# Memory keys and values projected inside the routers, with smaller reorderings of gates, layer norm and differential norm

## The diff under test

1. The raw rows of the memory are loaded earlier, into two places: once the context rows have been turned, and at the start of the short-convolution layer. TensorE turns them there (16 transposes each, one in the even layer, one in the short-convolution layer), and they are not normalised in place. ScalarE sums the squares of a row once; the root scales the rows when the projection is read out.
2. The chunk of the memory's projection weights stands before each expert stage's first chunk in the ring. Its 16 matmuls are placed between the router's steps, in groups of 3, 1, 3, 5, 1 and 3. In the third block the turns, the norms and the projections are gone.
3. The branch gates are 1/(1+exp(-g)) in place of a sigmoid, and the two SiLUs move behind the attention.
4. In the even layer 9 convolution taps and 7 conditioning chunks (3 before) come ahead of the attention, and the layer norm runs in its steps 8 to 12 instead of 11 to 17.
5. The differential norm's squares are taken on GpSimd as each head ends, and its gain is multiplied in with the root. The turns tagged dq, past and future use 4 banks instead of 2.

```diff
-ADA_FIRST = 3
+ADA_FIRST = 7
 ORDER3 = ((4, 0, 1, 2, 3), (0, 1, 2, 4, 3))
-MEMKV1_AFTER = 7
+MEM_K1_AT = 4
...
+    whole("memkv0", A["w_mem_kv_3"][0], 0, 8, 0, 512)
     moe(0)
     sc = A["sc_w_in_2"][0]
     for i in range(8):
         chunk(f"sc{i}", 8, 384, *[(P * j, rows_of(sc, 0, 8, 1024 * j + P * i, 1024 * j + P * i + P)) for j in range(3)])
     for i in range(2):
         whole(f"sc_out{i}", A["sc_w_out_2"][0], 0, 8, 512 * i, 512 * i + 512)
+    whole("memkv1", A["w_mem_kv_3"][1], 0, 8, 0, 512)
...
-        IN_FOUR_BANKS = ("h1", "hmoe0", "hmoe1", "ha0", "ha1", "hf0", "hf1", "hctx", "hm0", "hm1", "y", "m", "mix0", "mix1")
+        IN_FOUR_BANKS = ("h1", "hmoe0", "hmoe1", "ha0", "ha1", "hf0", "hf1", "hctx", "hm0", "hm1", "y", "m", "mix0", "mix1", "dq", "past", "future")
         def turn_bank(tag, pair_no):
-            return 4 + pair_no if tag in IN_FOUR_BANKS else 6 + pair_no % 2
+            return 4 + pair_no % 4 if tag in IN_FOUR_BANKS else 6 + pair_no % 2
...
+            waits(a, (dve_s, "in6.free1"), (act_s, "in6.free0"))
+            g = p1[:, :, GB:GB + 24]
+            a.activation(g, g, ACT.Exp, scale=-1.0).then_inc(*act_s.signals("gates b exp"))
             copy_acc("in3", in_dst[3], [0])
             turn_evac("qb", qb_items, 0)
             turn_evac("qa", qa_items, 0)
             copy_acc("in7", in_dst[7], [0])
+            attention_act("b1", units1, also=beside_act, scores=TWO)
             waits(a, (dve_s, "in7.free1"), (act_s, "in7.free0"))
-            g = p1[:, :, GB:GB + 24]
-            a.activation(g, g, ACT.Sigmoid).then_inc(*act_s.signals("gates b"))
             for z in (ZA, ZB):
                 v = p1[:, :, z:z + 512]
                 a.activation(v, v, ACT.Silu).then_inc(*act_s.signals(f"silu{z}"))
-            attention_act("b1", units1, also=beside_act, scores=TWO)
             gm_act(3, 1)
...
+            v.wait_ge(*act_s.after("gates b exp"))
+            g = p1[:, :, GB:GB + 24]
+            v.tensor_scalar(g, g, 1.0, None, ALU.add).then_inc(*dve_s.signals())
+            v.wait_ge(*dve_s.latest())
+            v.reciprocal(g, g).then_inc(*dve_s.signals("gates b"))
             turn_evac("qb", qb_items, 1)
             turn_evac("qa", qa_items, 1)
             copy_acc("in7", in_dst[7], [1])
-            v.wait_ge(*act_s.after("gates b"))
+            v.wait_ge(*dve_s.after("gates b"))
...
+        mem_raw = [view(2560, 2, D), view(6656, 2, D)]
+        hmT = [view(4608, 8, S), view(9984, 8, S)]
+        mkv = [view(13320 + 1024 * l, 2, 512) for l in range(2)]
+        mem_root = stats[:, 108:110]
+        hm_items = [feature_items(mem_raw[l], hmT[l], 8, scale=lambda k, l=l: col("mem_norm_3", 8 * l + k)) for l in range(2)]
...
-        ADA_COLUMNS = 10
+        ADA_COLUMNS = 6
+        TAPS_BEFORE = 9
...
+            loaded2(t_, "mem")
+            turn_pe("hm0", hm_items[0])
...
-                elif step == LN_AT + 3:
+                elif step == LN_AT + 2:
...
-                elif step == LN_AT + 6:
+                elif step == LN_AT + 4:
...
+            turn_evac("hm0", hm_items[0], 0)
+            for t in range(2):
+                a.activation(view(12920, 2, D)[:, t, :], mem_raw[0][:, t, :], ACT.Square, accum_out=stats[:, 104 + t:105 + t])\
+                    .then_inc(*act_s.signals(*(["nmem.ss"] if t else [])))
...
-            turn_evac("o2", o_items, 0)
             a.wait_ge(*dve_s.after("ln y"))
             for k in range(4):
                 a.activation(catT[:, 4 + k, :], cv[:, k, :], ACT.Silu, bias=col("ev_ln_b_2", k), scale=col("ev_ln_g_2", k))\
                     .then_inc(*act_s.signals(*(["ln silu"] if k == 3 else [])))
-        LN_AT = 11
+            turn_evac("o2", o_items, 0)
+        LN_AT = 8
+        TAPS_AT = [TAPS_BEFORE + n for n in (0, 3, 6, 9, 12, 15, 18, 20, 22)]
...
+            conv31(range(TAPS_BEFORE), [2, 3])
             turn_evac("kx", kx_items, 1)
             turn_evac("qx", qx_items, 1)
             mean = s_buf[:, 0, 0:S]
             def conv_and_norm(step):
+                if step == ADA_COLUMNS + 1:
+                    ada_columns_dve(1)
                 if step < LN_AT:
-                    conv31(range(3 * step, min(3 * step + 3, CONF_K)), [2, 3])
-                elif step == LN_AT:
-                    ada_columns_dve(1)
+                    conv31(range(TAPS_AT[step], TAPS_AT[step + 1]), [2, 3])
...
+        def load_mem(l):
+            nc.gpsimd.dma_start(mem_raw[l], A["mem_3"][0].rearrange("(t p) d -> p t d", p=P)).then_inc(s_side2["mem"], 16)
         def even_pool():
             g = nc.gpsimd
+            waits(g, (pe_s, "hctx.T3"))
+            load_mem(0)
             norm_pool("n2")
             head_norm_pool("ev_k_g", 2, tiles=4)
...
+            rstd_pool("nmem", stats[:, 104:106], stats[:, 106:108], mem_root, D, by=act_s)
...
+            waits(g, (pe_s, f"memkv{l}.acc1"))
...
+            mem_kv_act(l, 0)
             for p in (0, 2):
                 a.wait_ge(*pe_s.after(f"{tag}.xs now{p}"))
                 for k in (2 * p, 2 * p + 1):
                     a.activation(xsT[:, k, 0:CUT], now_bank(k), ACT.Identity, bias=shift_col(l, 3, k), scale=scale_col(l, 2, k))\
                         .then_inc(*act_s.signals(*([f"{tag}.now{p}"] if k % 2 else [])))
+            mem_kv_act(l, 1)
...
+        def mem_kv_act(l, t):
+            a = nc.scalar
+            waits(a, (pool_s, "nmem.rstd"), (pe_s, f"memkv{l}.acc{t}"))
+            a.activation(mkv[l][:, t, :], bank[2 - logits_bank(l) + t][:, :], ACT.Copy, scale=mem_root[:, t:t + 1]).then_inc(*act_s.signals(f"memkv{l}.free{t}"))
         def moe_pe(l):
             t_ = nc.tensor
             tag = f"moe{l}"
+            mem_order = (range(8), (1, 3, 5, 6, 0, 2, 4, 7))
+            mem_steps = itertools.product(range(2), range(8))
+            def mem_kv(n):
+                name, b = f"memkv{l}", 2 - logits_bank(l)
+                for t, i in itertools.islice(mem_steps, n):
+                    if i == 0:
+                        claim(b + t)
+                    if (t, i) == (0, 0):
+                        await_chunk(t_, name)
+                        waits(t_, *turned(f"hm{l}", hm_items[l]))
+                    k = mem_order[t][i]
+                    ins = t_.matmul(bank[b + t][:, :], hmT[l][:, k, P * t:P * t + P], slot(name)[:, k, :], start=(i == 0), stop=(i == 7))
+                    if i == 7:
+                        ins.then_inc(*pe_s.signals(f"{name}.acc{t}", *([f"used {name}"] if t else [])))
+                        lend(b + t, (act_s, f"{name}.free{t}"))
             waits(t_, (act_s, f"{tag}.e2"))
             router_pe(l, 0, range(4, 8))
+            mem_kv(3)
...
+            mem_kv(1)
             waits(t_, (act_s, f"{tag}.e3"))
             router_pe(l, 1, range(4, 6))
             waits(t_, (dve_s, f"{tag}.e4"))
             router_pe(l, 1, range(6, 8)).then_inc(*pe_s.signals(f"{tag}.logits"))
             lend(logits_bank(l), (dve_s, f"{tag}.scaled"))
+            mem_kv(3)
             claim(4, 5, 6, 7)
             t_.wait_ge(*dve_s.after(f"{tag}.aff"))
             for t in range(2):
                 ins = t_.transpose(bank[5][0:N_EXPERTS, P * t:P * t + P], aff[:, t, :], ident)
             ins.then_inc(*pe_s.signals(f"{tag}.affT"))
+            mem_kv(5)
             t_.wait_ge(*dve_s.after(f"{tag}.chosenT"))
             for t in range(2):
                 ins = t_.transpose(bank[4][:, N_EXPERTS * t:N_EXPERTS * t + N_EXPERTS], affT[0][:, P * t:P * t + P],
             t_.matmul(bank[5][:, N_EXPERTS:2 * N_EXPERTS], constant("before"), chosen[:, 1, :], start=True, stop=False, skip_group_check=True)
             t_.matmul(bank[5][:, N_EXPERTS:2 * N_EXPERTS], ones128, chosen[:, 0, :], start=False, stop=True, skip_group_check=True)\
                 .then_inc(*pe_s.signals(f"{tag}.place"))
+            mem_kv(1)
             for t in range(2):
                 waits(t_, (dve_s, f"{tag}.onehot{t}"), (act_s, f"{tag}.xn{t}"))
                 for k in range(8):
                     ins = t_.matmul(now_bank(k), xn[:, t, P * k:P * k + P], onehot_g[:, t, 0:CUT], start=(t == 0 and k % 2 == 0), stop=(t == 1), skip_group_check=True)
                     if t and k % 2:
                         ins.then_inc(*pe_s.signals(f"{tag}.xs now{k // 2}"))
-            claim(0, 1, 2, 3)
+            mem_kv(3)
             for p in range(4):
                 t_.wait_ge(*(act_s, dve_s)[p % 2].after(f"{tag}.now{p}"))
             first = chunks[f"{tag}_0g0"][0]
                     ins.then_inc(moe_used, 1)
                 t_.wait_ge(moe_scc, done + 1)
                 t_.wait_ge(moe_yc, done + 1)
+                if opens:
+                    claim(0, 1, 2, 3)
...
+                if i == 2:
+                    loaded2(t_, "mem", 2)
+                    turn_pe("hm1", hm_items[1])
...
-                if (l, i) == (0, MEMKV1_AFTER - 1):
-                    turn_pe("hm1", hm_items[1], before=[(dve_s, "nm1.xn1")])
```

(99 more changed lines are left out.)

7 lines of the change are left out of this document (removed).

## The program it belongs to

```python
def memory_cross_attention(q, mem, mem_norm_g, w_kv, qk_norm_g):
    kv = rms_norm_3(mem, mem_norm_g) @ w_kv          # (256, 1024) @ (1024, 512), once for each third-block layer
    k, v = jnp.split(kv, 2, axis=-1)
    k = rms_norm_3(k per head, qk_norm_g[1])
    ...
# first block:   g = jax.nn.sigmoid(branch_gate); y_b = o_b * jax.nn.silu(z_b)
# even layer:    g = depthwise_conv(g, conv_w) + conv_b       (31 taps, 512 channels)
#                g = jax.nn.silu(layer_norm(g, ln_g, ln_b))
# experts:       gates, idx = lax.top_k(softmax(h @ w_r).T, 32); then gate, up and down of each of 16 experts
# differential:  o = rms_norm_3(o, out_norm_g) * (1.0 - lam_init)   (6 heads of 128)
```

## Baseline

| what | value |
|---|---|
| median of 3 runs | 2405.91 us (2403.75 to 2406.43) |
| the profiled execution | 2401.21 us, span 2399.4 us |
| busy: TensorE, VectorE, ScalarE, GpSimd | 1980.5, 615.2, 282.5, 129.3 us |
| HBM read | 632.15 MB, 264 GB/s over the span |
| 600 to 1000 us and 1200 to 1600 us (experts) | DMA share about 1.0 at 424 to 426 GB/s |
| 1746 to 2399 us | TensorE busy 97% and more in most slices, DMA share 0.3 to 0.4 |
| 1723 to 1746 us (memory attention and differential norm) | TensorE busy 14.5 us, granted clock 0.78 |

### One profiled run, no edit

The page is one execution under the profiler, slowest core; times in us unless marked ns, Lnnn a source line. Parts: engine busy times, 40 slices in busy tenths (PEclk is TensorE's granted clock), DMA queues, the critical chain, the costliest instruction groups (busy, mean ns, idle before and its releaser), DMA issues.

```text
span 2399.4 us, 30222 instructions
## 1 busy us (share of the span) xinstructions
PE 1980.5 (83%) x12597; PEld 1167.2 (49%) x12597; DVE 615.2 (26%) x1725; ACT 282.5 (12%) x712; POOL 129.3 (5%) x167
## 2 busy tenths in 40 slices
PE   7999999887565565698856655669899999999999
PEld 3444557454222222385522222234568764558874
DVE  1323336731000000122200000023625421343440
ACT  1033401331000000101100000010410000210000
POOL 0100004500000000000000000001100000010000
PEclk9999999999878888899987888789999999999999
DMA  9566443928999999974799999997234444324430
GB/s 359 188 230 249 156 164 127 399 111 339 427 425 426 426 426 426 370 205 170 309 425 426 427 426 427 425 413 271 72 123 141 154 144 163 118 69 142 141 123 18
DMA packets 190543, 634.47 MB, mean 264 GB/s; under 512 B 6402, under 2 KB 90514, under 8 KB 157689
## 3 DMA queue, kind: packets, MB, share of 16 engines
q1 hardware_dynamic: 186016, 623.78, 67.1%
q0 software_dynamic: 1504, 5.83, 0.7%
q10 hardware_dynamic: 2936, 3.66, 0.4%
HBM read 632.15 MB, written 1.09 MB: 264 GB/s over the span
## 4 chain that ended last, share of the span: by engine, by line
PE 61%; DMA 32%; DVE 4%; ACT 1%; issue 1%; POOL 1%; SPq 0%; DVEq 0%; ACTq 0%; POOLq 0%
DMA ring<-in_moe_w_down 31%; PE bank L621 18%; PE bank L636 16%; PE bank L2385 6%; PE bank L1907 4%; PE bank L960 3%; PE bank L716 2%; PE bank L707 1%; PE bank L1891 1%; PE bank L545 1%; PE bank L2337 1%; DVE arena L1420 1%; PE bank L911 1%; PE bank L682 1%; PE bank L1924 1%
## 5 line engine op out<-in xcount | busy, mean ns | idle before, releaser
L1891 PE MATMUL bank<-ring,arena 128*32 128x256 f32 x4096 | 314.1, 462 | 201.6 <-DMA ring<-in_moe_w_up 124.7
L621 PE MATMUL bank<-ring,hT 128*128 128x512 f32 (+2 forms) x768 | 323.5, 579 | 5.7 <-DVE hT L569 3.4
L1891 PEld LDWEIGHTS bank<-ring,arena 128*32 128x32 f32 x4096 | 143.3, 128 | 358.8 <-DMA ring<-in_moe_w_up 161.2
L636 PE MATMUL bank<-xn,ring 128*128 128x256 f32 x1280 | 276.9, 379 | 0.0
L636 PEld LDWEIGHTS bank<-xn,ring 128*128 128x128 f32 x1280 | 243.4, 190 | 33.2 <-issue 0.5
L1907 PE MATMUL bank<-ring,arena 128*32 128x256 f32 x2048 | 163.3, 476 | 84.2 <-DMA ring<-in_moe_w_down 73.8
L621 PEld LDWEIGHTS bank<-ring,hT 128*128 128x128 f32 x768 | 144.9, 191 | 170.7 <-issue 168.1
L1907 PEld LDWEIGHTS bank<-ring,arena 128*32 128x32 f32 x2048 | 75.3, 132 | 160.2 <-DMA ring<-in_moe_w_down 80.9
L2385 PE MATMUL bank<-ring,arena 128*128 128x512 f32 x352 | 151.6, 592 | 0.0
L1750 DVE TENSOR_TENSOR arena<-arena,bank 128x256 f32<-128x256 f32 x32 | 13.5, 422 | 513.5 <-ACT arena L1809 513.5
L636 PE MATMUL bank<-hT,ring 128*128 128x256 f32 x512 | 112.9, 384 | 1.3 <-ACT arena L1303 1.3
(11 more groups left out here) (381 smaller groups left out, 1798.8 us busy)
## 6 DMA issues: line engine op xcount, KB each, us to landing
ring<-in_moe_w_gate SPq DMA_DIRECT2D x64, 2048.0 KB, 26.6
ring<-in_moe_w_up SPq DMA_DIRECT2D x64, 2048.0 KB, 26.2
ring<-in_moe_w_down SPq DMA_DIRECT2D x64, 2048.0 KB, 26.2
ring<-in_ada_w SPq DMA_DIRECT2D x24, 2048.0 KB, 9.8
ring<-in_w_up SPq DMA_DIRECT2D x44, 1024.0 KB, 6.8
ring<-in_w_in SPq DMA_DIRECT2D x11, 2048.0 KB, 14.1
ring<-in_w_down SPq DMA_DIRECT2D x10, 2048.0 KB, 7.9
ring<-in_w_out SPq DMA_DIRECT2D x6, 2048.0 KB, 18.1
```

The lines of the kernel that those rows point to most:

```text
L621: ins = t_.matmul(bank[b][:, 0:n], lhsT(k)[:, P * t:P * t + P], w[:, k, c0:c0 + n], start=(k == 0), stop=(k == kt - 1))
L636: ins = t_.matmul(bank[b][:, 256 * (j % 2):256 * (j % 2) + 256], w[:, k, P * j:P * j + P], rhs[:, k, :], start=(k == 0), stop=(k == 7), sk ...
L1891: ins = t_.matmul(bank[4][32 * j:32 * j + 32, at:at + 256], xs_now[b][:, 4 * (c % 2) + k, :], w[:, k, 256 * j:256 * j + 256], start=(c % 2 ...
```

## A guess before measuring

The prediction took the third block to be bound by TensorE and summed -31.3 + 3.9 + 7 - 4.5 - 4 - 3 + 3 = -28.9 us, giving 2378 us, range 2365 to 2390.

## On the chip

New time over old: 0.9878, so faster.

| what | before | changed |
|---|---|---|
| median | 2406.17 us (2403.75 to 2411.69, 4 runs) | 2374.64 us (2373.29 to 2380.01, 4 runs) |
| ratio to before, 95% interval | | 0.9878 [0.9852, 0.9903] |
| the same in a later job | 2403.46 us | 2374.09 us, 0.9889 [0.9845, 0.9933] |
| span of the profiled execution | 2399.4 us | 2371.8 us |
| busy TensorE, VectorE, ScalarE, GpSimd | 1980.5, 615.2, 282.5, 129.3 us | 1980.3, 605.5, 285.5, 131.6 us |

What follows compares the result with a forecast made beforehand.

Steps and rivals of the forecast that it cites:

- 31.3 us of TensorE's time: Third block, bound by TensorE: removing two turns and two projections saves 31.3 us, nearly all on the path.
- The two turns: At their new places, in stretches bound by TensorE, the memory's two turns still cost 3.9 us.
- The projections are hidden: Routers: about 13.8 us of projection instructions fit TensorE's idle time; 1 us charged on each router for groups outlasting their step.
- The stream of experts starts later: Expert stages: expert 0's last chunk waits for the memory's slot, a 4.9 us load ahead of the stream; 2.5 us charged each.
- The gates: TensorE waits from 154.2 to 160.1 us for table loads and SiLUs; some 4.5 us go.
- The even layer: Near VectorE's limit with its DMA full; 3 us charged for more conditioning ahead of the attention.
- the forecast mechanism: Even layer: more conditioning ahead of the attention has to wait for its chunks, with DMA full; 3 us charged.
- The differential norm and the banks: Differential norm, with TensorE busy 14.5 of 23 us, gives 4 us; the four banks give 3 us.
- The forecast of the total: Whole kernel: 2378 us, range 2365 to 2390; faster by over 0.2% at 0.95, within 0.2% 0.03, slower 0.02.

## Review

### Why the prediction was right, and which of its terms were not

The main cause of the 1.2% is that two projections and two turns of the memory, 31.3 us of TensorE's time, left the third block, which TensorE bounds, and that the projections, 27.5 us of it, went into the routers, where TensorE waited for other engines. In the third block the chain lost 2.0, 13.7 and 15.5 us, sum 31.3 us, as forecast from the lines of the kernel before (1.97 us for a turn, 13.73 us for a projection). Less 5.0 us for the turns at their new places and 5.6 us for later expert streams, and with 1.0 us won in the routers, that is 21.7 of the 27.6 us between the two spans. The memory's part alone made the kernel 0.80% faster (ratio 0.9920 [0.9875, 0.9964]); the whole change without the memory's part only 0.16% (0.9984 [0.9968, 1.0000]).

**The two turns cost 5.0 us where they went, 3.9 us were forecast.** The stretches that took them in grew by 1.8 and 3.2 us. In the second of them, the short-convolution layer's, the turn itself is 1.75 us; another 1.4 us stands ahead of it, where the last 32 instructions of the expert stage's down projections took 3.33 us instead of 1.98 us.

**The projections are hidden, better than forecast.** I had charged 1 us for each router, since some groups of matmuls would outlast the step that they hide behind. Measured: 21.83 and 22.05 us from the last output projection to the first expert matmul before, 21.44 us twice after. The 13.7 us fill TensorE's waits, and the gather behind them (the one-hot matmuls that pick each expert's tokens) runs faster: its 32 instructions took 6.65 us at a granted clock of 0.64 to 0.66, behind 8.2 us of idle time, and 3.57 us at 1.00, behind a TensorE that was busy 14.7 of 15 us. The gather in the chain of waits, before (first fence) and changed (second fence), and the busy time of the first router before, up to the gather and from it on (third fence):

```profile
539.81 6.65 PE bank L1858 x32
```

```profile
543.67 3.57 PE bank L1916 x32
```

```profile
526.50:539.80 13.30, 5.07 (x31) 4.03 (x29) 8.07 (x28) 4.36 (x7) 1.58 (x5) 0.71 0.43 158
539.80:548.40 8.60, 7.08 (x38) 6.75 (x42) 4.20 (x16) 2.89 (x5) 0.00 (x0) 0.66 0.00 0
```

The level of 1.2 GHz explains the first, that of 2.4 GHz the second. This agrees with the Trainium skill, page "TensorE: Matmul & The Clock Gate", section "What's actually happening": the array's default is the lower of two clocks, and activity lifts it. That the place matters was shown by moving the same 16 matmuls in one piece ahead of the router: the routers took 33.98 and 33.28 us, 12.2 us more on the mean, and the kernel took 2406.05 us, as much as before the change. Only 18.8 us of that loss lie in the routers and streams; the rest lies in code that is the same. So the idea that the DMA-bound expert stage swallows what stands ahead of it is wrong here: the stream of expert 1 starts when TensorE releases expert 0's first slot.

**The stream of experts starts later, as forecast.** I had charged 2.5 us for each layer, since expert 0's last chunk waits for the slot of the memory's weights. Measured: +3.0 and +2.6 us from the first expert matmul to the landing of the last chunk. With the two chunks left out and the matmuls kept, the routers stayed at 21.45 us and the streams fell to 449.0 and 449.1 us, the 449.0 and 448.9 us of before. With the chunks in the ring but all their matmuls ahead of the router, so that the slot is free before the stream begins, the streams took 449.1 and 448.8 us as well. So the cost lies in when the slot is released, and not in the chunk's bytes. The Trainium skill, page "DMA: Bandwidth & Descriptors", section "Anatomy of one DMA — SWDGE (gpsimd) path", says that a wait on a semaphore is made by the issuing sequencer, ahead of dispatch. That section tells of DMAs issued by GpSimd, and the ring is loaded by SyncE; the trace agrees for SyncE too, with 20.8 us in which its queue waits for the memory's last matmul.

**The gates gave 3.4 us, not 4.5.** The forecast said that TensorE waited from 154.2 to 160.1 us, and that 4.5 us of it would go. Before, the chain of waits ran in this time through a sigmoid, a table load, two SiLUs and another table load, 1.28 us each load:

```profile
154.71 0.24 ACT arena L1050
154.97 1.28 ACT L1053
156.27 2.00 ACT arena L1053 x2
158.29 1.28 ACT L748
```

They are out of the chain. But the forecast took the 5.9 us between two lines of the chain of waits for idle time of TensorE, and TensorE did other matmuls in about half of them. The busy times by stretch, before (first) and changed (second), show 2.9 us idle and a granted clock of 0.86, against 1.0 us idle and 1.00:

```profile
153.00:165.00 12.00, 9.10 (x38) 4.10 (x40) 2.30 (x12) 7.21 (x15) 0.00 (x0) 0.86 0.72 256
```

```profile
152.00:165.00 13.00, 12.05 (x63) 5.64 (x62) 3.38 (x20) 3.97 (x16) 0.00 (x0) 1.00 0.65 236
```

The Trainium skill, page "ScalarE: Activation LUTs", section "What ACT_TABLE_LOAD costs", has about 1283 ns for the load itself, which agrees with the 1.28 us here. The drain of about 1380 ns that the section adds to each switch does not show in this trace: the sigmoid ahead ends at 154.95 us, the load runs from 154.97 to 156.25 us, and the next SiLU starts at 156.27 us. From the last projection before the second attention to the first block's last gate projection it took 133.2 to 134.8 us in all six traces with the new gates, and 136.7 and 138.5 us in the two with the old ones.

**The even layer cost 4.7 us, not 3, and the forecast mechanism is borne out only in part.** I had said that 7 conditioning chunks ahead of the attention would have to wait for DMA. They do: TensorE waits 8.4 us for them, before 0.5 us, and the stretch is 4.7 us longer. But with the old order put back the waits fell to 0.9 us, the stretch only to 81.95 us, and the kernel took 2383.17 us (ratio 0.9890, the changed kernel 0.9878 and 0.9889). The time went into matmuls at a lower granted clock: the last 117 matmul instructions of the attention took 18.71 us at 0.74, and 15.43 us at 0.96 in the kernel before. The stretch took 78.42 us with neither part of the change and 83.2 and 83.3 us with both. With the new order alone it took 81.36 us, 2.9 us more, which is the forecast 3 us. With the old order and the memory's part it took 79.87 and 81.95 us in two kernels, 1.5 and 3.5 us more, and the forecast had left this part out. The two parts don't add up to one value, so what share belongs to which stays open. One small part is visible: the SiLUs now stand ahead of the evacuation of the turned attention, so a table load of 1.28 us and 2.08 us of SiLU lie in the chain between the attention and the output projection:

```profile
491.88 1.28 ACT L1418
493.18 2.08 ACT arena L1418 x4
```

**The differential norm and the banks, 7 us forecast, gave 6.1 us, and not for sure.** Differential and memory attention took 51.6 us before and 45.7 and 45.2 us in two traces of the changed kernel. But the same code took 49.3, 50.2, 50.6 and 50.7 us in four other kernels, and the old code 56.1 us in the kernel with the memory's part alone. The turn ahead of it took 2.63 us in one piece where it had taken 3.9 us, broken by evacuations. One of the last layer's turns won 1.8 us, of which 1.2 us were lost again in the stretch behind it, where the granted clock was 0.90 instead of 0.93; the stretch from the down projection to the end lost only 0.2 us. No run took the norm or the banks by itself.

The forecast of the total, 2378 us, is 3 us above the median of 2374.64 us, and the forecast change of -28.9 us stands against -27.6 us between the two spans. That it came so close is in part luck, as the terms that missed did so in both directions: the routers were put 3 us too high, and 1.0 us fell away at the kernel's start, which nobody had forecast; while the gates fell 1.1 us short and the norm and the banks 0.9 us, the even layer cost 1.7 us more, the turns 1.0 us and the streams 0.6 us. The forecast sum itself, -28.9 us from 2405.9 us, gives 2377 us and not 2378.

### What to carry to other kernels

Work that depends on nothing nearby belongs in the waits of the engine that bounds the kernel, cut into groups that fit them (one division into groups was run); the same work in one piece ahead of them cost 12 us for each router. Where a ring is refilled through one queue in order, count for every added chunk whose release the next loads stand behind; a chunk that is used just ahead of a DMA-bound stream delayed the whole stream here, by 2.6 and 3.0 us. A piece of the chain of waits on another engine is not yet idle time of this one: read its busy time in the same stretch first. Judge a change of a few us by the stretch it touches and by more than one kernel, since a stretch in which TensorE is partly idle can move as much without being touched.

### What the runs showed of the hardware

- The granted clock makes equal instructions differ by more than most terms of the sum. The 117 matmul instructions at the end of the even layer's attention took 15.43 us at 0.96 and 18.71 us at 0.74. The two traces of the changed kernel agree within 0.6 us in every stretch, but timed executions of one kernel can lie further apart: 2376 to 2398 us with the memory's part alone, 2388 to 2412 us with the projections ahead of the routers.
- So savings in stretches need not show in the total of a trace. Without the memory's chunks the two streams were 5.4 us shorter, yet its trace is 5.1 us longer than the changed kernel's; with the memory's part alone the routers, the streams and the third block's stretches all came out, and its trace is only 7.5 us shorter than that of the kernel before, where these stretches alone give 24 us. Whether the parts are worth more together than one by one is not shown: by ratios the memory's part gave 0.80% and the rest 0.16%, against 1.22% and 1.11% for both together, and the intervals are wider than the difference. That the clock makes all of this difference was read from stretches of one trace for each kernel, and was not isolated.
